# Gates: rotating temporary tiles and another order of GpSimd's queue

**Trace summary.** The page is one execution under the profiler, slowest core; times in us unless marked ns, Lnnn a source line. Parts: engine busy times, 40 slices in busy tenths (PEclk is TensorE's granted clock), DMA queues, the critical chain, the costliest instruction groups (busy, mean ns, idle before and its releaser), DMA issues.

```text
span 1091.9 us, 19557 instructions; the slowest of 8 cores (1087.9 to 1091.9 us)
## 1 busy us (share of the span) xinstructions
PE 1037.3 (95%) x5502; PEld 503.1 (46%) x5502; DVE 741.5 (68%) x1254; ACT 561.3 (51%) x1028; POOL 323.4 (30%) x407
## 2 busy tenths in 40 slices
PE   3899999999998989999999999999999999999998
PEld 2345456666544434444444444444444444444443
DVE  3577866666666666666666476676767777777776
ACT  3588889999697323333333345434344444444430
POOL 0000154450330387667583200432131404040000
PEclk9899999999999989999999999999999999999999
DMA  8685643553393313031211483204041322222007
GB/s 269 206 223 194 180 78 72 101 102 74 64 231 72 56 20 58 2 59 21 45 34 59 138 194 74 39 2 77 4 76 18 61 39 39 40 39 40 1 20 289
DMA packets 30630, 93.01 MB, mean 85 GB/s; under 512 B 2880, under 2 KB 15296, under 8 KB 24768
## 3 DMA queue, kind: packets, MB, share of 16 engines
q0 software_dynamic: 9376, 40.90, 21.5%
q1 hardware_dynamic: 21152, 50.86, 14.7%
HBM read 117.96 MB, written 12.58 MB: 120 GB/s over the span
## 4 chain that ended last, share of the span: by engine, by line
PE 82%; ACT 6%; issue 5%; DVE 4%; POOL 2%; DMA 1%; ACTq 0%; SPq 0%; DVEq 0%; POOLq 0%
PE ps L1116 20%; PE ps L1045 15%; PE ps L958 10%; PE ps L1009 5%; PE ps L1036 5%; PE ps L772 4%; PE ps L1064 3%; PE ps L738 2%; PE ps L797 2%; PE ps L1006 2%; PE ps L967 2%; PE ps L733 2%; POOL arena L609 2%; PE ps L810 1%; ACT arena L1245 1%
## 5 line engine op out<-in xcount | busy, mean ns | idle before, releaser
L1116 PE MATMUL ps<-arena 128*128 128x512 bf16 x1024 | 223.5, 379 | 0.0
L1702 DVE TENSOR_TENSOR arena<-ps,arena 128x512 f32<-128x512 f32 x256 | 173.2, 689 | 44.4 <-DVE arena L1702 27.0
L1045 PE MATMUL ps<-arena 128*128 128x512 bf16 x784 | 171.5, 379 | 0.0
L1116 PEld LDWEIGHTS ps<-arena 128*128 128x128 bf16 x1024 | 100.2, 98 | 120.8
L958 PE MATMUL ps<-arena 128*128 128x512 bf16 x588 | 134.4, 382 | 11.7 <-DVE arena L1604 8.5
L1045 PEld LDWEIGHTS ps<-arena 128*128 128x128 bf16 x784 | 76.7, 98 | 92.5
L1359 ACT ACTIVATE arena<-ps 128x512 f32<-128x512 f32 x28 | 16.7, 597 | 168.0 <-PE ps L1045 168.0
L609 POOL TENSOR_TENSOR arena<-arena 128x512 f32<-128x512 f32 (+1 forms) x64 | 83.1, 1328 | 67.3 <-DVE arena L1624 67.3
L958 PEld LDWEIGHTS ps<-arena 128*128 128x128 bf16 x588 | 56.8, 98 | 85.5 <-issue 20.3
L1624 DVE TENSOR_TENSOR arena<-arena,ps 128x512 f32<-128x512 f32 x96 | 65.7, 686 | 24.1 <-PE ps L1009 15.8
L1377 ACT ACTIVATE arena<-arena 128x512 bf16<-128x512 f32 x112 | 70.7, 631 | 10.6 <-ACT arena L1372 0.4
(11 more groups left out here) (169 smaller groups left out, 1619.1 us busy)
## 6 DMA issues: line engine op xcount, KB each, us to landing
arena<-xT SPq DMA_DIRECT2D x20, 1024.0 KB, 10.4
arena<-w_ff POOLq DMA_DIRECT2D x16, 1024.0 KB, 9.1
y<-arena SPq DMA_DIRECT2D x15, 512.0 KB, 3.0
arena<-w_qkv SPq DMA_DIRECT2D x6, 1024.0 KB, 14.8
arena<-w_gate POOLq DMA_DIRECT2D x12, 512.0 KB, 5.9
arena<-nabias_e POOLq DMA_DIRECT2D x4, 1024.0 KB, 9.8
xscratch<-arena SPq DMA_DIRECT2D x64, 64.0 KB, 2.3
arena<-xscratch SPq DMA_DIRECT2D x2, 2048.0 KB, 30.0
```

What stands on the lines that cost most here:

```text
L1045: ins = e.matmul(bank_of(P, j)[:], lhsT=lhsT[:, k, (P % 2) * 128:(P % 2) * 128 + 128], rhs=rhs[:, k, :], start=(start and k == 0), stop=(k ...
L1116: ins = e.matmul(second_bank(i)[:], lhsT=w2s[c % 2][:, fc, d * 128:(d + 1) * 128], rhs=aTb[n % 2][:, fc, (i // 8) * 512:(i // 8) * 512 + 512],
L1702: e.tensor_tensor(out=x1[tb][:, d, :], in0=second_bank(i)[:], in1=x1[tb][:, d, :], op=ALU.add).then_inc(v_f2, 1)
```

**Old kernel.**

- median of 3 runs: 1093.18 us (1093.13 to 1093.51)
- profiled execution, its own time: 1093.7 us
- span of its slowest core (core 7): 1091.9 us
- spans of all cores: 1087.9 to 1091.9 us
- TensorE matmul busy: 1037.3 us (95%)
- VectorE busy: 741.5 us (68%)
- ScalarE busy: 561.3 us (51%)
- GpSimd busy: 323.4 us (30%)
- chain that ended last: TensorE 82%, ScalarE 6%, issue 5%, VectorE 4%, GpSimd 2%

**Computes.**

```python
h = rmsnorm(x, norm1_g)
z = h @ w_in          # q/k/v | Fourier input | memory q | 3 branch gates
gates = sigmoid(z[..., o0:] + b_gate).reshape(B, S, 3, D_MODEL)
y_na  = neighbourhood_attention_2d(qa, ka, va, na_rpb) @ w_na_o
y_f   = fourier_mix(f_u) @ w_f
y_mem = memory_cross_attention(qm, km, vm) @ w_mem_o
merged = gates[:, :, 0] * y_na + gates[:, :, 1] * y_f + gates[:, :, 2] * y_mem
x = x + merged @ w_out
h2 = rmsnorm(x, norm2_g)
x = x + square(relu(h2 @ w_ff1)) @ w_ff2
```

**Modification.** Gate tiles are taken by gate_tile(G, j): a group's four tiles move by one place from one use of a set to the next, and waits for GpSimd's additions are counted for the tile taken (tile_added) rather than for a whole group. GpSimd's queue is written out by rounds of six groups: the sums of a branch's weights can be split in two parts that stand before and after a group's additions. VectorE does sum_h(0) after group 0 and differ_h(0) after group 3; they stood after groups 1 and 2.

```diff
             w = gw[pos]
             return w[:, 0:4, 0:128], w[:, 4:8, 0:128], w[:, 0:4, 128:256], w[:, 4:8, 128:256]
 
-        def gate_set(pos):
-
-            return set_x if pos == 0 else set_y
+        def gate_tile(G, j):
+
+            n, pos = G // 3, G % 3
+            if pos == 0:
+                return set_x[(j + n) % 4]
+            return set_y[(j + 2 * n + pos - 1) % 4]
+
+        def tile_added(G, j):
+
+            n, before = G // 3, (j + 1) % 4
+            return 8 * n + before + 1 if G % 3 == 2 else 8 * n - 3 + before
 
         mT = upper
 
...
                 square(i)
             e.wait_ge(p_wf, 8)
             e.dma_start(out=wout, in_=wview(w_out)).then_inc(d_wout, 16)
-            def sum_gate_weights(dcp, pos):
+            def sum_gate_weights(dcp, pos, lo, hi):
                 a11, a12, a21, a22 = gate_weights(pos)
                 sa, s5, s2 = gate_sums[pos]
                 e.wait_ge(d_wg[pos], 16 * (dcp + 1))
                 if dcp == 0:
                     e.wait_ge(p_g, gate_products(pos + 1))
-                e.tensor_tensor(out=sa, in0=a11, in1=a22, op=ALU.add).then_inc(g_gw, 1)
-                e.tensor_tensor(out=s5, in0=a11, in1=a12, op=ALU.add).then_inc(g_gw, 1)
-                e.tensor_tensor(out=a12, in0=a12, in1=a22, op=ALU.subtract).then_inc(g_gw, 1)
-                e.tensor_tensor(out=s2, in0=a21, in1=a22, op=ALU.add).then_inc(g_gw, 1)
-                e.tensor_tensor(out=a21, in0=a21, in1=a11, op=ALU.subtract).then_inc(g_gw, 1)
-
-            for G, (dcp, p, pos) in enumerate(GROUPS):
-                n = G // 3
+                todo = ((sa, a11, a22, ALU.add), (s5, a11, a12, ALU.add), (a12, a12, a22, ALU.subtract), (s2, a21, a22, ALU.add), (a21, a21, a11, ALU.subtract))
+                for out, x, y, op in todo[lo:hi]:
+                    e.tensor_tensor(out=out, in0=x, in1=y, op=op).then_inc(g_gw, 1)
+
+            def load_gate(dcp, pos):
+                e.wait_ge(p_g, gate_products(6 * (dcp - 1) + 3 + pos + 1))
+                e.dma_start(out=gw[pos], in_=wg_d[dcp, pos].rearrange("p (k c) -> p k c", k=8)).then_inc(d_wg[pos], 16)
+
+            def load_branch(dcp, pos):
+                e.wait_ge(p_y, 4 * (6 * (dcp - 1) + 3 + pos + 1))
+                e.dma_start(out=wo[pos], in_=wo_d[dcp, pos].rearrange("p (k c) -> p k c", k=4)).then_inc(d_wo[pos], 16)
+
+            def add_branches(G):
+                dcp, p, pos = GROUPS[G]
                 for j, (half, tk) in enumerate(PLACES):
-                    if pos > 0:
-                        dc, tb = 2 * dcp + half, 2 * p + tk
-                        e.wait_ge(v_m, 4 * G + j + 1)
-                        if pos == 2:
-                            e.wait_ge(g_ad, 8 * n + j + 1)
-                        out = set_x[j] if pos == 1 else mT[:, dc, tb * 512:(tb + 1) * 512]
-                        e.tensor_tensor(out=out, in0=set_x[j], in1=set_y[j], op=ALU.add).then_inc(g_ad, 1)
-                if n == 0:
-                    sum_gate_weights(0, pos)
-                if p == 1 and dcp < 3:
-                    e.wait_ge(p_g, gate_products(G + 1))
-                    e.dma_start(out=gw[pos], in_=wg_d[dcp + 1, pos].rearrange("p (k c) -> p k c", k=8)).then_inc(d_wg[pos], 16)
-                    if pos < 2:
-                        e.wait_ge(p_y, 4 * G + 4)
-                        e.dma_start(out=wo[pos], in_=wo_d[dcp + 1, pos].rearrange("p (k c) -> p k c", k=4)).then_inc(d_wo[pos], 16)
-                    if pos > 0:
-                        sum_gate_weights(dcp + 1, pos - 1)
-                if p == 0 and dcp > 0 and pos == 0:
-                    sum_gate_weights(dcp, 2)
+                    dc, tb = 2 * dcp + half, 2 * p + tk
+                    e.wait_ge(v_m, 4 * G + j + 1)
+                    if pos == 2:
+                        e.wait_ge(g_ad, 8 * (G // 3) + j + 1)
+                    x, y = gate_tile(G - pos, j), gate_tile(G, j)
+                    e.tensor_tensor(out=x if pos == 1 else mT[:, dc, tb * 512:(tb + 1) * 512], in0=x, in1=y, op=ALU.add).then_inc(g_ad, 1)
+
+            for dcp in range(4):
+                first = 6 * dcp
+                if dcp == 0:
+                    sum_gate_weights(0, 0, 0, 5)
+                else:
+                    sum_gate_weights(dcp, 1, 0, 5)
+                    sum_gate_weights(dcp, 2, 0, 5)
+                add_branches(first + 1)
+                if dcp == 0:
+                    sum_gate_weights(0, 1, 0, 2)
+                add_branches(first + 2)
+                if dcp == 0:
+                    sum_gate_weights(0, 1, 2, 5)
+                if dcp < 3:
+                    load_gate(dcp + 1, 0)
+                if dcp == 0:
+                    sum_gate_weights(0, 2, 0, 5)
+                if dcp < 3:
+                    sum_gate_weights(dcp + 1, 0, 0, 2)
+                    load_branch(dcp + 1, 0)
+                    load_gate(dcp + 1, 1)
+                add_branches(first + 4)
+                if dcp < 3:
+                    sum_gate_weights(dcp + 1, 0, 2, 5)
+                    load_branch(dcp + 1, 1)
+                    load_gate(dcp + 1, 2)
+                add_branches(first + 5)
 
             def sum_weights(c):
                 a11, a12, a21, a22 = first_weights(c)
...
 
             def gate_sigmoid(G, j):
                 dcp, p, pos = GROUPS[G]
-                n = G // 3
                 half = PLACES[j][0]
                 bcol = V_BG + BR[pos] * 8 + 2 * dcp + half
-                tile = gate_set(pos)[j]
+                tile = gate_tile(G, j)
                 src = tile if G >= 3 and j >= 2 else gate_bank(j)[:]
                 if G < 3:
                     e.wait_ge(p_g, gate_products(G) + j + 1)
...
                     e.wait_ge(p_g, gate_products(G) + (M5, M2)[j])
                 else:
                     e.wait_ge(v_gs, 6 * (G - 3) + (S_11, S_22)[j - 2])
-                if pos == 2:
-                    e.wait_ge(g_ad, 8 * n + j + 1)
-                elif n > 0:
-                    e.wait_ge(g_ad, 8 * (n - 1) + 4 + j + 1)
+                if G >= 2:
+                    if tile_added(G, j) > 0:
+                        e.wait_ge(g_ad, tile_added(G, j))
                 e.activation(out=tile, in_=src, func=AF.Sigmoid, bias=vec[:, bcol:bcol + 1]).then_inc(a_g, 1)
 
             for G in range(24):
...
 
             def combine_gates(G):
                 a, b, c, d = [gate_bank(j)[:] for j in range(4)]
-                pos, n = G % 3, G // 3
-                T, W = gate_set(pos)[2:4]
+                T, W = gate_tile(G, 2), gate_tile(G, 3)
                 V = snap
                 sums, prod = 6 * (G - 3), gate_products(G)
                 e.wait_ge(a_gs, G - 2)
                 e.wait_ge(p_g, prod + M4)
                 e.tensor_tensor(out=V, in0=b, in1=V, op=ALU.add).then_inc(v_gs, 1)
-                e.wait_ge(g_ad, 8 * n + 4 if pos == 2 else 8 * n)
+                e.wait_ge(g_ad, tile_added(G, 3))
                 e.wait_ge(v_gs, sums + S_V)
                 e.wait_ge(p_g, prod + M1)
                 e.tensor_tensor(out=W, in0=c, in1=V, op=ALU.add).then_inc(v_gs, 1)
                 e.wait_ge(a_g, 4 * G + 1)
+                e.wait_ge(g_ad, tile_added(G, 2))
                 e.tensor_tensor(out=T, in0=V, in1=a, op=ALU.subtract).then_inc(v_gs, 1)
                 e.wait_ge(v_gs, sums + S_W)
                 e.wait_ge(a_g, 4 * G + 2)
...
                 if G >= 3:
                     combine_gates(G)
                 for j in range(4):
-                    sg = gate_set(G % 3)[j]
+                    sg = gate_tile(G, j)
                     e.wait_ge(a_g, 4 * G + j + 1)
                     e.wait_ge(p_y, 4 * G + j + 1)
                     e.tensor_tensor(out=sg, in0=sg, in1=branch_bank(j)[:], op=ALU.mult).then_inc(v_m, 1)
                 if G == 0:
                     sum_h(1)
                     differ_h(1)
-                elif G == 1:
                     sum_h(0)
-                elif G == 2:
-                    e.wait_ge(p_g, 12)
+                elif G == 3:
                     differ_h(0)
 
 
```

**After the run.** Faster: a run takes 0.86% less time than it did.

The changed kernel takes 1084.01 us (1082.49 to 1085.18, 4 runs) beside 1093.18 us for the kernel before: ratio 0.9914, 95% interval [0.9895, 0.9934]. That is 9.2 us less, where 12 us were forecast. The profiled execution's slowest core spans 1081.6 us.

The account below looks back on a forecast made before the run. TensorE was taken to bound the kernel; 5.7 + 4.9 + 2.1 + 1.3 - 2.0 = 12.0 us gained, so 1093.2 - 12 = 1081.2 us, range 1078.0 to 1086.0 us.

Parts of the forecast that it names:

- Three recurring stops: Gate stage: three TensorE stops of 1.91 us for W, about 60 us apart, were all expected to go, gaining 5.7 us.
- about fourteen small gaps: Gate stage: gaps near 0.09 us before the last eight matmuls of further groups, W's wait, should go: 1.3 us together.
- GpSimd's sums moved ahead of the earlier group's additions: GpSimd's queue in the gate stage: two sums moved ahead, helping the three stops for W go; no separate size given.
- Groups 3 and 4: Entry to Strassen-like products: 4.9 us of stops for V and W and about 2.1 us at lower clock should go.
- the new waiting for V in group 4: Group 4: differ_h(0), two operations of up to 2.28 us, now queued between groups 3 and 4, costs 2 us.
- The way to a slower kernel: Early sums hold up group 4's additions some 10 us; TensorE waits about 6 us three times: near 1099 us; slower 0.04.

**Why the prediction was right and where it failed.**

The direction and the mechanism of the gain were right. The main cause of the measured 9.2 us (1093.18 to 1084.01 us) is that W no longer waits for the fourth of GpSimd's additions. With the rotation alone, GpSimd and VectorE in their old order, the kernel took 1080.36 us against 1093.79 us, and the groups from 5 on took 180.44 us, as in the whole change, against 189.32 us before.

*Three recurring stops and about fourteen small gaps, forecast at 5.7 + 1.3 = 7.0 us.* All went, and gave 8.88 us: the term was sized too small. A stop was counted as its idle time, 1.91 us; from the start of the branch products in front of group 6 to the end of that group the kernel before took 435.65 - 424.09 = 11.56 us on its chain, and the changed kernel 432.68 - 423.18 = 9.50 us, so a stop cost 2.06 us. The gaps were fewer than forecast and cost more: from group 5 on the chain of the kernel before has ten, not fourteen, of 0.09 to 0.12 us. One of 0.09 us was counted as just that, but the group with it took 4.32 + 0.09 + 1.89 = 6.30 us, where one without takes 6.04 us. Three stops of 2.06 us and ten gaps of about 0.27 us make up the 8.88 us.

*GpSimd's sums moved ahead of the earlier group's additions were held to help here.* They were not needed for it: with the rotation alone the stops were gone and the later groups took not a hundredth more. Without the rotation that order gained 5.0 of the 8.9 us in the later groups by itself (184.30 us there, 1083.22 us in all), but left the gaps, since W still waited for the last addition.

*Groups 3 and 4, forecast at 4.9 + 2.1 us gained less 2.0 us for the moved differ_h(0).* The step that failed is the last term, the new waiting for V in group 4. Two unbroken groups take 2 x (6.04 + 3.45) = 18.98 us. The kernel before took 26.37 us, so its losses there were 7.4 us, close to the forecast 7.0, and they went. But the changed kernel took 27.21 us: the new loss is 8.2 us and not 2.0, and the two groups became 0.84 us longer. TensorE stood 5.18 us for V in group 4, and twelve matmuls then took 5.28 us at a lowered clock, where they take 2.75 us without the stop. The error was to price differ_h(0) at up to 2.28 us an operation, from a place where it stood beside GpSimd's additions. In its new place it stood beside GpSimd's weight sums, which run back to back, and its first operation took 5.94 us, ending 1.09 us after them. That those sums did it is shown by holding them until differ_h(0) was done, with VectorE's queue left as it was: both operations took 1.22 us, TensorE stood 0.47 us, and the kernel took 1077.78 and 1078.33 us. The place in VectorE's queue cost little; the neighbour on GpSimd cost the rest. Putting VectorE's two moved operations, sum_h(0) and differ_h(0), back to their old places gave 1079.09 us.

The Trainium skill states, under "SBUF — State Buffer", section "Who interferes with whom", that a VectorE instruction with both inputs in SBUF contends with a GpSimd instruction that reads SBUF. The traces agree: differ_h(0), with both inputs in SBUF, took 5.94 us beside the sums and 1.22 us without them, while the write of W that ran beside the same sums where these were held, with one input from PSUM, took 0.69 us.

*The way to a slower kernel, early sums that wait for weights and hold up group 4's additions.* Such waits came, 9.3 us in two places and 4.7 us at the longest, and TensorE did not stop for them.

So two errors of opposite sign, 1.9 us too little for the later groups and 5.8 us too much for groups 3 and 4, turn the 12.0 us forecast into 8.0 us in the gate stage of the profiled cores, where the kernel as a whole gained 9.2 us. That the forecast of 1081.2 us came within 2.8 us of the measured time is in part luck: the errors partly cancelled, and about 1.1 us of the gain lies outside the gate stage's compared parts.

**What to carry to other kernels.**

Let the tile that is written first in a group be the one that was freed first in the group before; a rotation by one place did that here and gained more alone (1080.36 us) than with the two reorderings beside it (1084.01 us). When an operation moves in one engine's queue, price it beside what the other engine will run at the new time, not at the old one: kept off GpSimd's sums, the same reorderings gave 1077.78 and 1078.33 us. A short gap in front of a matmul run costs more than its idle time: compare the length of whole groups.

**What the runs showed of the hardware that was not expected.**

A VectorE operation that had to share with GpSimd did not always get its turn when the running GpSimd instruction ended. In the changed kernel the first operation of differ_h(0) came at 400.14 us and ended 1.09 us after the run of sums, of about 1.12 us each, which ended at 404.99 us; alone such an operation takes 1.21 us, so it was held until about then, four whole sums after the one it met. Seven of the eight cores show 5.92 to 5.94 us; on core 3 it took 3.72 us and the next operation 2.17 us, and there GpSimd's seven sums took 9.78 us instead of 7.81. Beside the first sums of the same kernel, an operation of sum_h got its turn at the next end of a sum and took 1.48 us. The Trainium skill, under "SBUF — State Buffer", section "SBUF: two separate sides", calls the port shared by the two engines an exclusive lock that the first comer holds for its whole instruction. Had the turn passed on when the running sum ended, the wait would have been some 0.4 us (an estimate from the sums' starts); here it outlasted four further sums, and the measurement decides. What picks the winner between two sums was not tried and stays open.

TensorE's granted clock fell to its lower level, 1.2 of 2.4 GHz, behind the stop of 5.18 us (0.50 between 408 and 413.4 us), and in the kernel before (0.50 between 400.5 and 404 us) behind stops of 2.14 and 2.76 us with four matmuls between. With the rotation alone, where only the stop of 2.14 us was left, twelve matmuls took 2.75 us behind it, as they did behind the stop of 0.47 us where the sums were held. Of what the moved differ_h(0) cost, 5.28 - 2.75 = 2.5 us came from the clock in the twelve matmuls behind the stop, beside the 5.18 us of standing.
